# Weight loads as four column pieces: 512 rows of 1 KB instead of 128 rows of 4 KB

**Profiler page.** The page is one execution under the profiler, slowest core; times in us unless marked ns, Lnnn a source line. Parts: engine busy times, 40 slices in busy tenths (PEclk is TensorE's granted clock), DMA queues, the critical chain, the costliest instruction groups (busy, mean ns, idle before and its releaser), DMA issues.

```text
span 2871.7 us, 44555 instructions; the slowest of 8 cores (2853.9 to 2871.7 us)
## 1 busy us (share of the span) xinstructions
PE 2713.1 (94%) x14528; PEld 1427.4 (50%) x14528; DVE 1873.7 (65%) x1924; ACT 1376.2 (48%) x2322; POOL 1162.5 (40%) x1665
## 2 busy tenths in 40 slices
PE   4798999999999799999999989999999989999998
PEld 2453444565465344466556434446645634445653
DVE  3577874675477787377457788557736778746763
ACT  4575442454276544255347644335526754424542
POOL 3353542333355454234245454324315635423431
PEclk8898999999999899999999999999999999999999
DMA  8439764844644994493470887476446097638432
GB/s 194 95 68 237 158 116 108 173 84 75 146 87 94 223 169 77 128 163 68 104 162 27 180 189 143 94 143 126 74 120 143 16 249 155 119 88 169 74 63 79
DMA packets 223187, 357.47 MB, mean 124 GB/s; under 512 B 143664, under 2 KB 144560, under 8 KB 222960
## 3 DMA queue, kind: packets, MB, share of 16 engines
q0 software_dynamic: 45504, 164.12, 34.1%
q1 hardware_dynamic: 177456, 190.50, 25.0%
HBM read 415.79 MB, written 69.84 MB: 169 GB/s over the span
## 4 chain that ended last, share of the span: by engine, by line
PE 79%; DMA 7%; DVE 5%; issue 5%; ACT 2%; POOL 2%; SPq 0%; DVEq 0%; POOLq 0%; ACTq 0%
PE psum_all L620 22%; PE psum_all L656 22%; PE psum_all L639 19%; PE psum_all L555 13%; DMA sb_h<-sb_hs 4%; DMA sb_w<-wts 3%; PE psum_all L597 2%; DVE sb_hs L892 2%; ACT sb_hs L737 1%; POOL sb_w L1081 1%; DVE sb_tp L900 1%; POOL sb_ss L1096 1%; DVE sb_r L974 1%; PE psum_all L568 0%; PE psum_all L576 0%
## 5 line engine op out<-in xcount | busy, mean ns | idle before, releaser
L1199 POOL TENSOR_TENSOR sb_r<-sb_r 128x1024 bf16<-128x1024 f32 (+1 forms) x176 | 439.8, 2499 | 633.1 <-DVE sb_r L989 388.9
L639 PE MATMUL psum_all<-sb_h,sb_w 128*128 128x512 bf16 x2816 | 635.3, 388 | 46.2 <-DVE sb_tp L900 26.6
L656 PE MATMUL psum_all<-sb_h,sb_w 128*128 128x370 bf16 x4224 | 664.0, 320 | 5.2 <-DVE sb_r L989 4.1
L620 PE MATMUL psum_all<-sb_w,sb_r 128*128 128x512 bf16 (+1 forms) x2992 | 647.6, 379 | 0.0
L555 PE MATMUL psum_all<-sb_h,sb_w 128*128 128x368 bf16 (+2 forms) x3072 | 502.6, 318 | 42.6 <-DMA sb_h<-sb_hs 24.3
L656 PEld LDWEIGHTS psum_all<-sb_h,sb_w 128*128 128x128 bf16 x4224 | 412.6, 98 | 256.5 <-issue 8.7
L639 PEld LDWEIGHTS psum_all<-sb_h,sb_w 128*128 128x128 bf16 x2816 | 279.1, 100 | 400.7 <-issue 86.5
L620 PEld LDWEIGHTS psum_all<-sb_w,sb_r 128*128 128x128 bf16 (+1 forms) x2992 | 294.3, 99 | 351.9 <-issue 2.9
L555 PEld LDWEIGHTS psum_all<-sb_h,sb_w 128*128 128x128 bf16 x3072 | 301.5, 99 | 216.7 <-issue 52.6
L892 DVE SCALAR_TENSOR_TENSOR sb_hs<-sb_x,sb_ss,sb_g 128x1024 bf16<-128x1024 f32 (+1 forms) x136 | 246.8, 1815 | 232.7 <-POOL sb_ss L1096 195.4
L900 DVE SCALAR_TENSOR_TENSOR sb_tp<-psum_all,sb_ss,sb_g 128x1024 f32<-128x1024 f32 (+1 forms) x136 | 174.0, 1279 | 280.9 <-POOL sb_ss L1096 269.1
(11 more groups left out here) (69 smaller groups left out, 2064.2 us busy)
## 6 DMA issues: line engine op xcount, KB each, us to landing
sb_w<-wts POOLq DMA_DIRECT2D x312, 512.0 KB, 8.8
res<-sb_x SPq DMA_DIRECT2D x112, 512.0 KB, 5.1
sb_x<-res SPq DMA_DIRECT2D x112, 512.0 KB, 5.4
sb_x<-xp SPq DMA_DIRECT2D x32, 512.0 KB, 5.9
sb_g<-gains SPq DMA_DIRECT2D x17, 512.0 KB, 9.5
yp<-sb_x SPq DMA_DIRECT2D x16, 512.0 KB, 2.9
sb_h<-sb_hs SPq DMA_TRANSPOSE x130, 4.1
res<-sb_x SPq DMA_DIRECT2D x7, 256.0 KB, 24.9
```

Of the source, the lines that this page charges most:

```text
L620: m = pe.i.matmul(bank(2 * k + hf, 0, 512, p), src[kt].ap(a - base, a - base + p), w.ap(c0, c0 + 512), start=kt == 0, stop=kt == NPAIR - 1)
L639: m = pe.i.matmul(bank(ua_pair[l, i, t_] * 2 + c, 0, 512), w.ap(c0, c0 + 128), hv[kt].ap(512 * c, 512 * c + 512), start=kt == 0, stop=kt = ...
L656: m = pe.i.matmul(bank(k, 0, 370), w.ap(c0, c0 + 128), hv[kt].ap(a - 2, a + 368), start=kt == 0, stop=kt == KT - 1)
L1199: pool.i.tensor_tensor(dst, b_r[:, g:g + n], b_r[:, v:v + n], ALU.mult).then_inc(P_GATE.h, P_GATE.up((l, blk, i)))
```

**Old kernel.**

| what | before |
|---|---|
| time, median of 3 runs | 2879.67 us (2878.59 to 2881.53) |
| time of the profiled execution: its span, slowest core | 2871.7 us |
| TensorE (PE) busy | 2713.1 us, 94% |
| VectorE (DVE), ScalarE (ACT), GpSimd (POOL) busy | 65%, 48%, 40% |
| software DMA queue (the weights): packets, MB, share of 16 engines | 45504, 164.12 MB, 34.1% |
| hardware DMA queue: packets, MB, share | 177456, 190.50 MB, 25.0% |
| chain of waits: PE, DMA, DVE, issue, ACT, POOL | 79%, 7%, 5%, 5%, 2%, 2% |
| in the chain: sb_h<-sb_hs (transposes), sb_w<-wts (weights) | 4%, 3% |
| issue of a weight load on GpSimd (L1081, x312), min/median/max | 527/591/752 ns |
| issue of a pool_mix load on GpSimd (L1087, x4, 128 rows, 128 KB) | 527/600/600 ns |
| weight load from issue to landing, min/median/max | 4.9/8.8/37.2 us |

**Computes.**

```python
h  = rmsnorm(x, g_pre_mix)
z  = h @ w_in                                  # [v_pool | B | C | u], 4 x 512 columns
ya = pooling_means(v) @ pool_mix * pool_scale  # head group A
yb = B * causal_dwconv(C * u)                  # head group B
x  = x + rmsnorm(concat(head_rmsnorm(ya), head_rmsnorm(yb)) @ w_out, g_post_mix)
h  = rmsnorm(x, g_pre_ffn)
up = causal_dwconv(h @ w_up)                   # 2 * D_FF columns
x  = x + rmsnorm((silu(up[..., :D_FF]) * up[..., D_FF:]) @ w_down, g_post_ffn)
```

**Change tried.** A unit is packed as four pieces of 128 partitions x 512 columns, one after the other in DRAM. A load gives its SBUF side as partition, piece, column, so that it moves 512 rows of 1 KB (BF16) into SBUF; a row is 2 KB of F32 in DRAM. The number of loads, their order, their waits and their bytes are as before.

```diff
@@ pack_weights
-    return out
+    return np.ascontiguousarray(out.reshape(L, len(tab), 128, 4, UNIT // 4).transpose(0, 1, 3, 2, 4))
@@ build_nc
-    wts_d = nc.dram_tensor("wts", [L, len(tab), 128, UNIT], F32, kind="ExternalInput").ap()
+    wts_d = nc.dram_tensor("wts", [L, len(tab), 4, 128, UNIT // 4], F32, kind="ExternalInput").ap()
@@ run_pool, weights
-                    pool.i.dma_start(out=wslot[k].ap(0, UNIT),
-                                     in_=wts_d[unit_source(q)]).then_inc(W_IN[k].h, W_IN[k].up(q))
+                    pool.i.dma_start(out=wslot[k].ap(0, UNIT).rearrange("p (c n) -> p c n", c=4),
+                                     in_=wts_d[unit_source(q)].rearrange("c p n -> p c n")).then_inc(W_IN[k].h, W_IN[k].up(q))
```

**Predicted.** TensorE was taken as busy for 94% of the span, so only its few waits and GpSimd's early weight issues could move. 2880 + 26 + 8 gave about 2913 us, 8 times in 10 between 2877 and 2965.

**Outcome.** New time over old: 1.0112, so slower.

The changed kernel took 2917.1 us (median of four runs, 2904.65 to 3275.3) beside 2880.6 us for the kernel before (four runs). The ratio is 1.0112, with a 95% interval of 1.0069 to 1.0155: slower by about 1.1%, or 32 us. The changed kernel's median holds one run (3275.3 us) in which the cores of one die had a lower granted clock; the ratio leaves it out, and where later series were disturbed in the same way, kernels are compared by the mean span of cores 0 to 3 in the runs where those cores were not.

The account below looks back on a forecast made before the run.

Parts of the forecast that it names:

- the burst behind block a: Eleven weight loads before FFN block b: GpSimd issues each 0.6 us slower, delaying the post-norm root; 26 us over four layers.
- the layer change: Where DMA engines are 97% busy and TensorE waits for weights: smaller packets and slower issue cost about 8 us.
- the issue's time goes with the rows: GpSimd load issue: wholly with rows adds 1.6 us each (70 us), a third about 0.55 (24 us); 0.6 taken.
- few per cent: At the change of layer, extra DMA time from quarter-size packets, some 2 us for each of three changes.
- In the up phases nothing: Up phases: a unit is needed only each 5 us and GpSimd has time to spare, so no cost counted.
- Shorter weight packets let transposes through sooner: Other side: issue hardly depends on rows, transposes and residual loads pass sooner; perhaps 15 us back, 2865 us; faster 0.12.
- The 4% of the chain: Share of the chain of waits that the forecast gave to transposes and residual loads, which might pass sooner.

**Why the prediction was right in its sum and wrong in its terms.**

The forecast was 2913 us, slower, and the ratio gives 2880.6 x 1.0112 = 2913 us. That is largely luck, since its terms were off in both directions: 26 us forecast for the burst behind block a and 5 measured, 8 for the layer change and 20 measured, nothing for the output product and 14 measured, and 6 us given back in layer 0 that the sum did not hold.

- The main cause of the measured outcome is that loads of 512 short rows are slower inside the DMA engines in the two stretches of a layer in which these are full, the start of the z product and the output product. Around a layer change the same 5.77 MB of weights took 62.0% instead of 51.6% of the engines' time, weights alone on the engines came at 0.80 instead of 0.96 MB in 5 us, and beside the other queue they got 0.49 MB where they had got 0.87 (means of all cores). z stages grew by 19.6 us in all and output products by 14.2, of a net 34 us. With GpSimd's issue time lengthened alone, loads as before, the kernel took 15 us more than before, and z stages were 5.0 us and output products 2.6 us shorter than with the change on the same chip: some 25 us belong to the transfers, before some 7 that they give back in layer 0. With pieces only for 208 of the 312 loads, none of them for z or the output product, the kernel took no longer than before (2925.5 and 2925.0 us, means of cores 0 to 3 on a chip where both are longer).
- "Issue takes 0.6 us longer, and eleven issues stand ahead of a root that nothing hides: 26 us." The mechanism was right: TensorE's wait behind block a grew with the burst. The size was off by a factor of five. The issue grew by 0.21 us, the burst from 5.88 to 8.21 us, and the up product of block b behind it by 2.3 us in two layers, 0.8 and 0 in the others, 5.4 us in all. The step that failed is that the issue's time goes with the rows: a mean of 586 ns at 128 rows, 755 at 256 and 798 at 512, so most of the step comes with the first split. And where the burst had been held up before, by 1.57 and 2.33 us in the last two layers, the longer issue took little or nothing more.
- "At the change of layer more packets cost a few per cent of DMA time; about 8 us." This term was mis-sized, and no row stood behind its "few per cent": the weights' share of the engines' time rose by a fifth and the z stages by 19.6 us. The forecast counted the weights' own packets and left out that the two queues went packet for packet, so that beside shorter weight packets the other transfers move more: 2.14 MB instead of 1.24 in the first 35 us of a z stage, while the weights get 4.44 instead of 5.49.
- The output product was not in the sum at all. Its first transpose lands just behind the last of its weight loads, and these come later: the transpose took 5.1 us before and 8.8 after in the mean of all cores and layers. Four times 3.7 us are the missing 14.
- "In the up phases nothing." Right for the up product a: 1 us. (A unit is needed there each 8.4 us, 22 in 184.7, and not each 5 as the forecast had it.)
- "Shorter weight packets let transposes through sooner; that would give back 15 us." The mechanism was right, transposes at the layer change landed in 14.4 instead of 26.9 us, but it pays only in layer 0, where TensorE's longest wait for one fell from 24.3 to 18.1 us: 5.9 us in all. At the other layer changes TensorE waits for weights, and what goes sooner goes ahead of them. (The 4% of the chain that the forecast gave to transposes and residual loads were the transposes alone.)

The Trainium skill's page "DMA: Bandwidth & Descriptors" (Queues, rings and completion order) says that a DMA engine goes round the queues that have work, a packet at a time. The trace agrees as far as its counts go, 560 packets beside 560 in 5 us; whether the engine takes them in ones or in groups, as the page has it, no run here shows.

Still open: how the z stages' loss splits between slower packets and lost turns, as no run separates the two, and why two pieces were worse than four. One reading points to slower packets: in the first 35 us of a z stage the weights' packets took nearly the same share of the engines' time, 89.4% before and 87.9% after, for 19% fewer bytes. But packet times overlap, and waiting for the other queue may be in them, so this is no proof.

**What to carry to other kernels.**

Look where the DMA engines are full before splitting a transfer's rows: outside of such stretches short rows cost nothing measurable here, inside they cost bytes per microsecond and, beside another queue, bytes to that queue. Two queues with work at once moved equal numbers of packets here, so the row size of a load also decides who waits for whom, and the transfer that the critical engine waits for gains from the longer rows. Shortening the rows of the others is no cure: with the residual and the gains in 1 KB rows too, the kernel took 2955 us beside 2925 for the kernel before on the same chip. A longer issue on GpSimd ahead of work that others wait for cost its full length where nothing else held it up, 2.3 us for a burst of eleven.

**What the hardware showed unexpectedly.**

- The issue of a load on GpSimd rose with the first split and hardly with the second: 591 ns (median) at 128 rows, 759 at 256, 803 at 512.
- Two queues with work at once moved nearly equal numbers of packets in 5 us, at some 250 bytes beside 4 KB (214 and 213) as at some 430 bytes beside 1 KB (719 and 718).
- The rate of a load alone on the engines fell with the first split as well: 0.96 MB in 5 us with 128 rows of 4 KB, 0.76 to 0.81 with 256 rows of 2 KB, 0.80 with 512 rows of 1 KB.
- Two pieces lost more than four: 45 beside 28 us on one chip.
